# Holding fewer weight tiles at the layer borders, in a four-layer transformer kernel on one core

### What is the reference?

```python
# layers 0 and 1 (mixers: MLA attention, dilated attention)
h = h + rms_norm(y, g[1])
h = h + rms_norm(swiglu(rms_norm(h, g[2]), ffn_w_in[i], ffn_w_out[i]), g[3])
h = h + (p[i] @ ple_w_proj[i]) * jax.nn.sigmoid(h @ ple_w_gate[i])
# layers 2 and 3 (mixer: retention, block attention and convolution)
mix = hybrid_mixer(x, w_in[l], conv_w[l], w_out[l], rel_bias)
x = layer_norm(DN_ALPHA * x + mix, ln1_g[l], ln1_b[l])
f = conv_ffn(x, w_up[l], ffn_conv_w[l], w_down[l])
x = layer_norm(DN_ALPHA * x + f, ln2_g[l], ln2_b[l])
```

### What was edited?

The number of tiles begun on block 0 alone falls from 3 to 2 at the feed-forwards of layers 0 and 1, from 4 to 3 at those of layers 2 and 3, and from 4 to 3 chunks in the mixers of layers 2 and 3; the dilated layer keeps 2. The PSUM banks of the begun rows move with it. In ScalarE's border the calls that split one and two chunks further ahead are gone. A begun tile's weight slot is released (chunk_used) after its transposes instead of after its block 1 matmuls, so the separate semaphore rows_turned falls away, and VectorE's first four tiles go into its loop.

```diff
--- before.py
+++ after.py
@@ -95,12 +95,9 @@
            T_RET2: (6, 7), T_RET3: (6, 7)}
 Y_AT = {("wo", 0): (3, 5), ("wo", 1): (0, 3), ("out", 0): (0, 6)}
 FFN_AT = (2, 4, 4, 4)
-ROWS_AT = {T_FFN0: ((3, 4, 7), (5, 6, 0)), T_DIL: ((4, 5), (6, 7)), T_FFN1: ((0, 1, 5), (4, 3, 0)),
-           T_FFN2: ((0, 1, 6, 7), (4, 5, 0, 1)), T_FFN3: ((0, 1, 6, 7), (4, 5, 0, 1))}
-FOUR_BEGUN = (T_MIX2, T_FFN2, T_MIX3, T_FFN3)
-BEGUN = {t: len(at[0]) for t, at in ROWS_AT.items()}
-BEGUN_BEFORE = {t: sum(BEGUN[u] for u in ROWS_AT if u < t) for t in ROWS_AT}
-FIRST_OF = {T_FFN0: C_IN[0], T_DIL: C_DIL, T_FFN1: C_IN[1], T_FFN2: C_IN[2], T_FFN3: C_IN[3]}
+ROWS_AT = {T_FFN0: ((3, 4), (7, 0)), T_DIL: ((4, 5), (6, 7)), T_FFN1: ((0, 1), (3, 5)),
+           T_FFN2: ((0, 1, 6), (7, 0, 1)), T_FFN3: ((0, 1, 6), (7, 0, 1))}
+ROWS_BEFORE = {t: TB * sum(len(ROWS_AT[u][0]) for u in ROWS_AT if u < t) for t in ROWS_AT}
 R_AT = {T_FFN0: 7, T_DIL: 7, T_FFN1: 0}
 BIAS_AT = (0, 1, 2, 7)
 GAINED = (T_MLA, T_MLA_C, T_FFN0, T_DIL, T_FFN1)
@@ -280,7 +277,6 @@
         rows_ready = sem("rows_ready")
         rows_made = sem("rows_made")
         rows_copied = sem("rows_copied")
-        rows_turned = sem("rows_turned")
         y0_ready = sem("y0_ready")
         r_ready = sem("r_ready")
         r_turned = sem("r_turned")
@@ -468,18 +464,18 @@
             def begin_tiles(t, c, bank0):
 
 
-                held = BEGUN[t]
+                held = len(ROWS_AT[t][0])
 
                 def part(k, hi, lo, tb):
                     tok = slice(tb * P, (tb + 1) * P)
                     firsts, bank = ROWS_AT[t][0], ROWS_AT[t][tb][k]
                     if tb == 1 and bank in firsts:
-                        pe.wait_ge(rows_copied, TB * BEGUN_BEFORE[t] + firsts.index(bank) + 1)
+                        pe.wait_ge(rows_copied, ROWS_BEFORE[t] + firsts.index(bank) + 1)
                     for kt in range(KT):
                         arrive(t, tb, kt)
                         ins = split_x(psum[:, bank, 0:2 * P], xt_hi[:, kt, tok], xt_lo[:, kt, tok],
                                       hi[:, kt, :], lo[:, kt, :], kt == 0, kt == KT - 1)
-                    ins.then_inc(chunk_used if tb == 1 else rows_made, 1)
+                    ins.then_inc(rows_made, 1)
 
                 views = []
                 for k in range(held):
@@ -490,13 +486,13 @@
                 for k in range(held):
                     part(k, *views[k], 1)
                 for k in range(held):
-                    pe.wait_ge(rows_copied, TB * BEGUN_BEFORE[t] + held + k + 1)
+                    pe.wait_ge(rows_copied, ROWS_BEFORE[t] + held + k + 1)
                     for half in range(2):
                         for tb in range(TB):
                             at = half * SEQ + tb * P
                             ins = nc.tensor.transpose(psum[:, bank0 + k, at:at + P],
                                                       first_rows[:, k, tb, half * P:(half + 1) * P], ident[:, :])
-                    ins.then_inc(rows_turned, 1)
+                    ins.then_inc(chunk_used, 1)
                 return held
 
             def tiles_product(c, bank):
@@ -864,8 +860,8 @@
                                       kt == 0, kt == KT - 1)
                     return ins
 
-                begin(t, range(c, c + 4), BANK, mix_part)
-                for k in range(4, 6):
+                begin(t, range(c, c + 3), BANK, mix_part)
+                for k in range(3, 6):
                     b, half = divmod(k, 2)
                     if k == 4:
                         pe.wait_ge(ret_copied, 3 * n + 1)
@@ -1008,34 +1004,29 @@
 
             def border(t, y, c, normed):
 
-                held = BEGUN.get(t, 0)
 
                 for tb in range(TB):
                     if y is not None:
                         y_squares(y, tb)
                     if tb == 1:
                         ahead(c, LEAD)
-                        if t in FOUR_BEGUN:
-                            ahead(c + 1, LEAD)
-                        copy_rows(t, 0, range(held - 2))
+                        copy_rows(t, 0, False)
                     turn_hi_block(t, xt_hi, tb)
                     if normed:
                         act.wait_ge(rows_ready, rows_of(t) + tb + 1)
                         h_squares(tb)
-                ahead(c + 1, LEAD)
-                copy_rows(t, 0, range(max(held - 2, 0), held))
-                ahead(c + 2, LEAD)
-                copy_rows(t, 1, range(held))
-
-            def copy_rows(t, tb, ks):
-
-                for k in ks:
-                    if tb == 0:
-                        act.wait_ge(rows_made, BEGUN_BEFORE[t] + k + 1)
-                    else:
-                        act.wait_ge(chunk_used, FIRST_OF[t] + k + 1)
-                    nc.scalar.activation(first_rows[:, k, tb, :], psum[:, ROWS_AT[t][tb][k], 0:2 * P],
-                                         ACT.Copy).then_inc(rows_copied, 1)
+                copy_rows(t, 0, True)
+                copy_rows(t, 1, False)
+                copy_rows(t, 1, True)
+
+            def copy_rows(t, tb, last):
+
+                if t in ROWS_AT:
+                    held = len(ROWS_AT[t][0])
+                    for k in (held - 1,) if last else range(held - 1):
+                        act.wait_ge(rows_made, ROWS_BEFORE[t] + tb * held + k + 1)
+                        nc.scalar.activation(first_rows[:, k, tb, :], psum[:, ROWS_AT[t][tb][k], 0:2 * P],
+                                             ACT.Copy).then_inc(rows_copied, 1)
 
             def load_gain(row, slot):
                 act.dma_start(gbuf[:, slot, :], gain_rows[row:row + 1, :].to_broadcast([P, D])).then_inc(g_in[slot], 16)
@@ -1492,11 +1483,8 @@
             def ffn(l):
                 def tile(u, i):
                     bank = psum[:, FFN_AT[l] + u % LANES, :]
-                    j = u if i is None else u + LANES + LANES * i
-                    if i is None and j < BEGUN[T_FFN[l]]:
-                        dve.wait_ge(rows_turned, BEGUN_BEFORE[T_FFN[l]] + j + 1)
-                    else:
-                        dve.wait_ge(chunk_used, C_IN[l] + j + 1)
+                    j = u if i is None else u + LANES * i
+                    dve.wait_ge(chunk_used, C_IN[l] + j + 1)
                     if l < 2:
                         v.tensor_tensor(conv[:, u % LANES, :], bank[:, 0:SEQ], rb_ffn[:, :], ALU.mult).then_inc(conv_ready, 1)
                         step(v.tensor_tensor(bank[:, SEQ:2 * SEQ], bank[:, SEQ:2 * SEQ], rb_ffn[:, :], ALU.mult))
@@ -1518,9 +1506,7 @@
                     v.tensor_tensor(lo, up, hi.bitcast(F32), ALU.subtract).then_inc(hidden_ready, 1)
 
                 full = FT // LANES
-                for u in range(LANES):
-                    tile(u, None)
-                with loop(full - 1, LANES * (3 if l < 2 else 4)) as i:
+                with loop(full, LANES * (3 if l < 2 else 4)) as i:
                     for u in range(LANES):
                         tile(u, i)
                 for u in range(full * LANES, FT):
@@ -1673,12 +1659,9 @@
             rms_r()
             r_rows(rb_dil, 2, T_DIL)
 
-            def d_qk(u, par, pair, begun=False):
-
-                if begun:
-                    dve.wait_ge(rows_turned, BEGUN_BEFORE[T_DIL] + u + 1)
-                else:
-                    dve.wait_ge(chunk_used, C_DIL + 6 * pair + u + 1)
+            def d_qk(u, par, pair):
+
+                dve.wait_ge(chunk_used, C_DIL + 6 * pair + u + 1)
                 v.tensor_tensor(dqk[:, par, u], psum[:, u % 2, :].rearrange("p (a t) -> p a t", a=2),
                                 rb_dil[:, :].unsqueeze(1).to_broadcast([P, 2, SEQ]), ALU.mult).then_inc(dqk_copied, 1)
 
@@ -1707,7 +1690,7 @@
                                 ot_hi[:, sl, :].rearrange("p j t -> p (j t)").bitcast(F32), ALU.subtract).then_inc(d_ready, 1)
 
             for u in range(NG):
-                d_qk(u, 0, 0, u < BEGUN[T_DIL])
+                d_qk(u, 0, 0)
             d_step(0, 0, 1)
             with loop(PAIRS // 2 - 1, 2 * (2 * 2 + 1)) as i:
                 for u in range(2):
```

### What does the profiler show before the change?

How to read it: one execution, slowest core, us unless ns; L and a number is a source line. 1 busy time by engine, 2 the same in 40 slices (tenths; PEclk the granted TensorE clock), 3 DMA queues, 4 the chain that set the end, 5 groups by cost and what they waited for, 6 DMA issues and landing times.

```text
span 1573.6 us, 24241 instructions
## 1 busy us (share of the span) xinstructions
PE 1492.2 (95%) x10254; PEld 1367.6 (87%) x10254; DVE 627.9 (40%) x1270; ACT 677.9 (43%) x847; POOL 1058.9 (67%) x255
## 2 busy tenths in 40 slices
PE   6989999999999999999999999799999997999997
PEld 5878999878999999789987779689998797799985
DVE  5554434023322322253331345645440468544413
ACT  5675434344543444453333535334333344343330
POOL 4256888866666555659787666548788584558782
PEclk9999999999999999999999999899999999999999
DMA  6374555545554545345554554244555553345561
GB/s 214 101 293 152 197 187 180 187 169 185 186 165 151 178 152 179 132 174 188 187 182 161 194 211 171 80 170 152 187 202 199 213 197 119 107 165 184 187 214 54
DMA packets 63382, 271.72 MB, mean 173 GB/s; under 512 B 5978, under 2 KB 28688, under 8 KB 36273
## 3 DMA queue, kind: packets, MB, share of 16 engines
q1 hardware_dynamic: 38300, 242.62, 45.2%
q10 hardware_dynamic: 24981, 27.61, 5.2%
HBM read 269.08 MB, written 8.21 MB: 176 GB/s over the span
## 4 chain that ended last, share of the span: by engine, by line
PE 80%; DVE 8%; ACT 5%; POOL 4%; DMA 2%; issue 1%; DVEq 0%
PE psum L418 77%; POOL w_lo L410 4%; ACT w_hi L966 2%; PE psum L777 1%; DMA raw<-w_mix 1%; PE psum L566 1%; ACT lanes L992 1%; DVE lanes L1764 1%; ACT prob L1156 0%; DVE lanes L1760 0%; DVE prob L1632 0%; DVE newton L1399 0%; DVE var L1788 0%; DVE nmax L1634 0%; DVE rstd L1406 0%
## 5 line engine op out<-in xcount | busy, mean ns | idle before, releaser
L410 POOL TENSOR_TENSOR w_lo<-raw,w_hi 128x2048 fp32r<-128x2048 f32 (+3 forms) x251 | 1058.7, 4233 | 486.9 <-ACT w_hi L966 486.3
L966 ACT ACTIVATE w_hi<-raw 128x2048 fp32r<-128x2048 f32 (+3 forms) x251 | 439.7, 1756 | 190.5 <-DMA raw<-w_tail 121.1
L418 PE MATMUL psum<-xt_hi,w_hi 128*128 128x256 f32 x1728 | 493.4, 286 | 7.4 <-DVE ht_lo L1518 4.3
L418 PE MATMUL psum<-xt_hi,w_lo 128*128 128x256 f32 x1728 | 490.4, 284 | 0.0
L418 PE MATMUL psum<-xt_lo,w_hi 128*128 128x256 f32 x1728 | 490.3, 284 | 0.0
L418 PEld LDWEIGHTS psum<-xt_hi,w_hi 128*128 128x128 f32 x1728 | 333.0, 193 | 14.5 <-issue 8.2
L418 PEld LDWEIGHTS psum<-xt_lo,w_hi 128*128 128x128 f32 x1728 | 332.9, 193 | 0.1
L418 PEld LDWEIGHTS psum<-xt_hi,w_lo 128*128 128x128 f32 x1728 | 332.9, 193 | 0.0
L418 PE MATMUL psum<-w_hi,xt_hi 128*128 128x256 f32 (+3 forms) x664 | 216.4, 334 | 13.7 <-POOL w_lo L410 9.3
L418 PE MATMUL psum<-w_lo,xt_hi 128*128 128x256 f32 (+3 forms) x664 | 213.1, 329 | 0.0
L418 PE MATMUL psum<-w_hi,xt_lo 128*128 128x256 f32 (+3 forms) x664 | 212.7, 328 | 0.0
(11 more groups left out here) (202 smaller groups left out, 1434.3 us busy)
## 6 DMA issues: line engine op xcount, KB each, us to landing
raw<-w_tail SPq DMA_DIRECT2D x156, 1024.0 KB, 4.9
raw<-w_dil SPq DMA_DIRECT2D x24, 1024.0 KB, 4.9
raw<-w_mix SPq DMA_DIRECT2D x24, 1024.0 KB, 4.9
raw<-w_dil SPq DMA_DIRECT2D x16, 576.0 KB, 4.2
bias_tiles<-bias_rows ACTq DMA_DIRECT2D x1, 6912.0 KB
gbuf<-gain_rows ACTq DMA_DIRECT2D x12, 512.0 KB, 7.3
dbias<-bias_tiles ACTq DMA_DIRECT2D x16, 384.0 KB, 6.5
raw<-w_mla_a SPq DMA_DIRECT2D x3, 1024.0 KB, 7.9
```

The lines of the kernel that those rows point to most:

```text
L410: nc.gpsimd.tensor_tensor(w_lo[:, s, 0:width], raw[:, s, 0:width], w_hi[:, s, 0:width].bitcast(F32), ALU.subtract).then_inc(lo_split, 1)
L418: return nc.tensor.matmul(dst, lhsT, rhs, start=start, stop=stop)
L966: nc.scalar.activation(w_hi[:, s, 0:width], raw[:, s, 0:width], ACT.Copy).then_inc(hi_split, 1)
```

### How long did it take before?

| quantity | value |
|---|---|
| median of 3 runs | 1575.38 us (1575.29 to 1576.68) |
| the profiled execution | 1575.38 us, its span 1573.6 us |
| PE busy | 1492.2 us (95%) |
| PEld busy | 1367.6 us (87%) |
| POOL busy | 1058.9 us (67%) |
| ACT busy | 677.9 us (43%) |
| DVE busy | 627.9 us (40%) |
| chain that ended last | PE 80%, DVE 8%, ACT 5%, POOL 4%, DMA 2%, issue 1% |
| mean granted clock of TensorE | 0.984 |

### What did the forecast say?

It took TensorE's waits at the borders, for late second-block rows and late-split chunks, plus lost clock, as deciding. Terms 2.8 + 2.6 + 0.9 + 9 - 3 = +12 us; forecast 1586.5 us, range 1579.5 to 1592.5.

### What happened to the run time?

Change in run time: +0.61%.

The changed kernel takes 1584.01 us (median of 6 runs, 1583.26 to 1586.24) where the kernel before takes 1575.56 us in the same sittings. The ratio is 1.0061, 95% interval 1.005 to 1.0072: slower by 0.6%, or 8 to 10 us. The span of the profiled execution grew from 1573.6 to 1583.1 us.

What follows compares the result with a forecast made beforehand.

Steps and rivals of the forecast that it cites:

- The idle time at the feed-forwards of layers 0 and 1: At these two borders TensorE idles 3.4 us for the second block's rows; +1.4 us net each.
- The wait behind the transposes at layers 2 and 3: Late split of the fourth chunk leaves TensorE about 5.7 us idle at each feed-forward; +1.3 us net, twice.
- The gain in the mixer of layer 2: A weight transfer of 8.87 us there is released one half tile earlier: -2 to -3 us.
- the case named for the other side: Clock holds in new gaps, layer 2's mixer regains 4 us, dropped transposes save 2: about 1575 us; faster 2%, within 0.2% 7%.
- The mixer of layer 3: Layer 3's mixer loses 0.9 us, plus 1 us for the clock.
- The clock term: New idles lower the granted clock: about 2 us each at layers 0 to 3, 1 us in layer 3's mixer.
- The dilated layer: This layer still begins two tiles and has slack: about 0 change.

### Why was the prediction right, and where terms were off?

**Main cause.** The change makes two moves at once. One lowers the number of weight tiles (chunks, in the mixers) begun on the first token block. The other drops the calls that let ScalarE split one and two chunks further ahead inside the border. The first alone made the kernel faster: 1569.93 us against 1576.72 us in the same sitting. The second is the loss: with the changed kernel's look-ahead put back and all else left, it took 1571.02 us in place of 1584.01 (0.9974 of the kernel before, in place of 1.0061). At the feed-forwards of layers 2 and 3 the fourth chunk is split only after ScalarE's last row copy, and TensorE waits 5.6 us for 1.9 us of ScalarE and 4.6 us of GpSimd, of which the transposes hide about 1. Compared where the clock was at full speed on both sides (the changed kernel with filler matmuls, which only keep TensorE busy, in every new gap, against the lower counts alone), each of those two feed-forwards takes 5.9 us longer, 200.59 against 194.69 us and 209.03 against 203.12 us. That is 11.8 us in all, more than the whole net loss. These two kernels also differ in when a begun tile's slot is released. With the look-ahead put back and the late release kept, the two feed-forwards took 196.73 and 205.34 us, of which a clock fall accounts for up to 1.7 us each, which leaves 0.5 us or so per border for the release and nearly all of the 5.9 for the late split. Layers 0 and 1 show the same from the other side: with three tiles begun there again and the short look-ahead kept, TensorE got a wait of 5.2 to 5.3 us on GpSimd in each, and the kernel took 1594.66 us.

**The direction and the size** were forecast right: 1586.5 us in a range of 1579.5 to 1592.5, measured 1584.01. The terms of the sum were less right than the total: two errors, in the clock and in the nets at layers 2 and 3, went opposite ways, and that they partly cancelled was luck. (The sum of the terms, +12.3 us, would have given 1587.7.)

**The idle time at the feed-forwards of layers 0 and 1** was put at 3.4 us on the late rows of h, +1.4 us net each. The trace has a wait of 3.2 us there, up from almost none, and where the clock stayed up the feed-forward of layer 0 took +1.56 us. The figures named for the net (3.4 of idle, less 0.5 of transposes, less a 1 us wait that goes) give 1.9, not 1.4. The traces do give 1.4: 3.2 now, less 0.3 before, less the 1.0 us wait on GpSimd and the 0.5 us of transposes.

**The wait behind the transposes at layers 2 and 3** was put at 5.7 us, and is 5.6. Its net, without the clock, was put at +1.3 us, since the old schedule had waits of its own, and that was too small. The two sides of the net were left unsplit, and the runs separate them: the lower count gives back 4.5 us per feed-forward, up to 1.7 of which is the clock fall of the kernel before, and the late split takes 5.9 at full clock. That is 5.9 - 2.8 = 3.1 us without the clock; the trace of the changed kernel, with its falls taken off in the same way, gives +2.2 at layer 2 and +2.7 at layer 3. The gain was there to be seen. The kernel before waited 2.1 us at its fifth tile on the hidden rows of the first, whose PSUM bank it needs, and another 0.9 us on GpSimd behind that, with a low-clock stretch in between. With three tiles begun, the next tile has a free bank, and with the counts alone lowered that wait is gone.

**The gain in the mixer of layer 2** was put at 2 to 3 us and measured 4.13. The weight transfer of 8.87 us left the chain, and so did the wait of 1.9 us and the low clock behind it (0.68 over 932 to 936 us before, 1.00 after). With the mixers' count lowered alone that mixer took 3.7 us less. Here the clock's share was undersized; the case named for the other side, 4 us with the clock drop, had it right.

**The mixer of layer 3** was put at +0.9 us and 1 us of clock, and took 2.70 us more. Its clock fell once, worth up to 1.7 us, which leaves 1.0. With that border's gap filled it took 132.87 us against 131.63 before, +1.24.

**The clock term was oversized.** It was put at 9 us: 2 us at each of four feed-forwards and 1 us in the mixer of layer 3, taking every new gap as a fall to the lower level. Summing (1 - granted clock) x 4 us over the stretches, the profiled run after lost 1.7 us at the feed-forward of layer 1, 3.4 at layer 2, 1.7 at layer 3, 1.7 in the mixer of layer 3 and none at layer 0, or 8.5 us. The kernel before already lost 5.1 us (1.7 in the mixer of layer 2, 1.7 at each of the feed-forwards of layers 2 and 3). On the five borders of that term the increase is 8.5 - 3.4 = 5.1 us, not 9. Each of these sums is an upper bound on what its falls cost, since a fall that begins inside a wait costs nothing until the wait ends.

**The sum, term by term**, from the stretches of the two traces:

| term | put at | measured |
|---|---|---|
| feed-forwards of layers 0 and 1, without clock | +2.8 | +2.9 |
| feed-forwards of layers 2 and 3, without clock | +2.6 | +4.9 |
| mixer of layer 3, without clock | +0.9 | +1.0 |
| clock at these five borders | +9 | +5.1 |
| mixer of layer 2 | -3 | -4.1 |
| sum | +12.3 | +9.8 |

**What decides a single fall** stays open. A gap makes it likely, not certain: the same wait of 3.2 us was followed by a fall at the feed-forward of layer 1 and by none at layer 0, and in the run with the look-ahead put back it was the other way round. It differs between executions too: eight executions of that kernel took 1569.68 to 1575.64 us, and the two longest had the lowest mean granted clocks (0.982 and 0.979, the others 0.983 to 0.985). The page "TensorE: Matmul & The Clock Gate" of the Trainium skill, section "What's actually happening", says that the window in which activity is watched runs freely and does not start anew with a kernel, so that the point of a transition depends on where the work lands in it. These runs agree with that, though they do not test it: equal gaps in equal code gave 0.80 in one border and 1.00 in the other.

**That idle time costs clock at all** holds. With filler matmuls in the gaps of all five borders the clock there did not fall and the changed kernel ran about 6 us faster by the ratios (1.0023 against 1.0061), although TensorE did more work.

**The dilated layer** was put at no change and measured +0.02 us. The strongest way to the other side, that the clock would hold in the new gaps and save the balance, did not come.

### What carries over to other kernels?

Begun work and look-ahead have to be set together. Tiles begun on the first half of the data hide a late second half, but the engine that splits or converts the next weights must be told, in program order, to prepare the tile that comes after the begun ones before it starts waiting for them. Find, for each border, what the consumer runs next, and follow that chunk back through each preparing engine. When a change bundles a count, a look-ahead and a release, price both sides of each net separately; here a gain of 0.4% was hidden under a loss of more than twice its size.

### What was not expected of the hardware?

Gaps of about 2 us were enough for a fall at times. In the kernel before, after the wait of 2.1 us that ended at 1063.57 us, with TensorE busy for 0.43 us of 2, the granted clock was 0.57 from 1064 to 1068 us. After a wait of 2.0 us at the feed-forward of layer 2 it stayed at 1.00 in the changed kernel, and it dropped to 0.75 and 0.82 in the two 4 us stretches there when filler stood only in the later wait on GpSimd. The falls cost 1.2 to 2.5 us per border, by the stretches of the changed kernel against those with filler in every new gap (feed-forward 1: 196.78 against 195.24; feed-forward 2: 203.10 against 200.59; feed-forward 3: 210.26 against 209.03).
